# Inverting the gated-DeltaNet matrices: levels up to 32x32 on compact block diagonals, in four groups of 32 TensorE columns; one K-by-K and one K-by-Q product for both directions

**Trace summary.** One profiled execution on the slowest core, in us unless ns is written; L12 is line 12 of the kernel. 1 busy time (PEld: TensorE's weight loads), 2 busy tenths in 40 slices (PEclk: granted clock), 3 DMA queues, 4 the chain that ended last, 5 costly groups with the idle time before them and its releaser, 6 DMA issues. The chain is left out here.

```text
span 3359.6 us, 54895 instructions
## 1 busy us (share of the span) xinstructions
PE 3183.3 (95%) x22530; PEld 2882.3 (86%) x22530; DVE 1307.0 (39%) x2414; ACT 871.5 (26%) x1762; POOL 2088.8 (62%) x2507
## 2 busy tenths in 40 slices
PE   6899999999999999999997999999999999999996
PEld 1489888899998997879986998898999999787996
DVE  1246557552222113442126557557323311345112
ACT  1413334331111213331015234334111122233000
POOL 3284525436666787537877734534678888643886
PEclk9999999999999999999999999999999999999998
DMA  8533423413444222113232322322233222111323
GB/s 321 188 103 95 143 83 107 133 59 121 137 132 132 79 70 65 38 38 106 75 105 74 119 65 68 107 65 68 72 85 86 82 72 77 51 44 32 117 76 110
DMA packets 121995, 319.27 MB, mean 95 GB/s; under 512 B 18256, under 2 KB 27600, under 8 KB 120592
## 3 DMA queue, kind: packets, MB, share of 16 engines
q1 hardware_dynamic: 91008, 263.37, 25.2%
q10 hardware_dynamic: 30736, 52.40, 4.6%
HBM read 302.63 MB, written 13.08 MB: 94 GB/s over the span
## 5 line engine op out<-in xcount | busy, mean ns | idle before, releaser
L465 POOL TENSOR_SCALAR w_hi<-raw 128x256 fp32r<-128x256 f32 x1232 | 1057.9, 884 | 1210.3 <-PE projection L565 732.1
L470 POOL TENSOR_TENSOR w_lo<-raw,w_hi 128x256 fp32r<-128x256 f32 x1232 | 981.0, 827 | 0.0
L563 PE MATMUL projection<-h_hi,w_hi 128*128 128x320 f32 x2304 | 762.3, 331 | 6.9 <-ACTq L1279 4.0
L565 PE MATMUL projection<-h_hi,w_lo 128*128 128x320 f32 x2304 | 715.7, 311 | 0.0
L564 PE MATMUL projection<-h_lo,w_hi 128*128 128x320 f32 x2304 | 715.1, 310 | 0.0
L510 PE MATMUL projection<-h_hi,w_hi 128*128 128x320 f32 x1984 | 616.6, 311 | 20.8 <-POOLq L475 18.6
L511 PE MATMUL projection<-h_lo,w_hi 128*128 128x320 f32 x1984 | 614.0, 309 | 0.0
L512 PE MATMUL projection<-h_hi,w_lo 128*128 128x320 f32 x1984 | 614.0, 309 | 0.0
L563 PEld LDWEIGHTS projection<-h_hi,w_hi 128*128 128x128 f32 x2304 | 436.8, 190 | 52.0 <-issue 48.9
L564 PEld LDWEIGHTS projection<-h_lo,w_hi 128*128 128x128 f32 x2304 | 437.3, 190 | 0.0
L565 PEld LDWEIGHTS projection<-h_hi,w_lo 128*128 128x128 f32 x2304 | 435.6, 189 | 0.0
(11 more groups left out here) (381 smaller groups left out, 4463.2 us busy)
## 6 DMA issues: line engine op xcount, KB each, us to landing
raw<-in_w_stream SPq DMA_DIRECT2D x308, 512.0 KB, 3.6
fill<-in_w_fill SPq DMA_DIRECT2D x256, 256.0 KB, 2.6
work<-in_w_ada SPq DMA_DIRECT2D x64, 512.0 KB, 4.9
work<-rows ACTq DMA_DIRECT2D x32, 320.0 KB, 4.1
xo<-rows ACTq DMA_DIRECT2D x32, 320.0 KB, 4.5
xo<-in_x ACTq DMA_DIRECT2D x1, 5120.0 KB, 16.6
work<-in_x ACTq DMA_DIRECT2D x16, 320.0 KB, 5.0
x_kept<-xo ACTq DMA_DIRECT2D x4, 1280.0 KB, 4.5
```

What stands on the lines that cost most here:

```text
L465: nc.gpsimd.tensor_scalar(w_hi[:, s, cs, :], raw[:, s, cs, :], 1.0, None, ALU.mult).then_inc(split_part, 1)
L470: nc.gpsimd.tensor_tensor(w_lo[:, s, cs, :], raw[:, s, cs, :], w_hi[:, s, cs, :].bitcast(F32), ALU.subtract).then_inc(split_part, 1)
L563: mm(o, w_hi[:, half, c, :], h_hi[:, k, hs], start=(k == 0), stop=False)
L565: last = mm(o, w_lo[:, half, c, :], h_hi[:, k, hs], start=False, stop=(k == KT - 1))
```

**Timings so far.**

- median of 3 runs: 3364.97 us (3364.04 to 3365.09)
- the profiled execution's own time: 3361.37 us
- its span (first to last instruction): 3359.6 us
- PE busy: 3183.3 us, 95% of the span
- DVE, ACT, POOL busy: 1307.0, 871.5, 2088.8 us
- mean granted TensorE clock: 0.984 of full
- one GDN head in layer 0, in layer 1: about 131 us, about 126 us (eight heads in all)

**Computes.**

```python
a = jnp.where(strict, jnp.einsum('bhncd,bhnsd->bhncs', kb, k) * decay, 0.0)   # kb = k * beta
t = lax.linalg.triangular_solve(a + eye, jnp.broadcast_to(eye, a.shape),
                                left_side=True, lower=True, unit_diagonal=True)
u = jnp.einsum('bhncs,bhnsv->bhncv', t, vb)
w = jnp.einsum('bhncs,bhnsk->bhnck', t, kb * jnp.exp(g)[..., None])
qk = jnp.einsum('bhncd,bhnsd->bhncs', q, k) * decay
```

**Change tried.** Levels 0 to 4 no longer work on whole 128x128 tiles. Up to blocks of 32x32 the inverse is block diagonal, so its four blocks per tile are kept side by side as 32 columns (BINV and BINV_T, 160 columns for five tiles, both in `xo` buffer 11). `each_block` forms the product: per tile four matmuls of 32 weight columns with 32 moving columns, group g of the PE columns for block g, 20 matmuls where `each_tile` has 5. KK is masked once, to its four diagonal blocks (`own_group`), and LEVEL stays so through levels 0 to 4; the mask of a level is put on PROD instead. DVE, not ACT, takes PROD out of PSUM, spreads it over four groups and masks it in one instruction. The subtraction and the transpose shrink from 640 to 160 columns. After level 4 DVE spreads BINV and BINV_T into the whole INV and INV_T; levels 5 and 6 are as before.

The product of K with K is formed once; beta is put into the decay instead (DECAY_B takes the place of KB), so kk and qk are two products per head and not four. Cells move: 7 behind kk and qk, two in each of levels 0 to 4, two more after level 4, one each in levels 5 and 6; one is left for `ahead.finish`. A constant of 36 columns is added, and the buffer `cond_t` shares its place with `mul`.

```diff
-        KB, DECAY, KK, QK = [wt(14), xt(14)], [wt(7), wt(15)], [wt(9), xt(12)], [wt(16), xt(13)]
+        DECAY_B, DECAY, KK, QK = [wt(14), xt(14)], [wt(7), wt(15)], [wt(9), xt(12)], [wt(16), xt(13)]
...
@@ PE
+            def each_block(out, lhs, rhs):
+                last = None
+                for t in range(TILES):
+                    for g in range(ROW_GROUPS):
+                        cols = slice(t * P + g * BLOCK, t * P + (g + 1) * BLOCK)
+                        last = mm(out[g * BLOCK:(g + 1) * BLOCK, t * BLOCK:(t + 1) * BLOCK], lhs[:, cols],
+                                  rhs(t), start=True, stop=True)
+                return last
...
-                    for d in range(2):
-                        B.wait("dve", f"kb{d}")
...
-                        B.did(each_tile(wa, wt(1), KB[d]), f"kk{d}")
...
-                        B.did(each_tile(wb, wt(1), wt(0)), f"qk{d}")
-                        ahead.cells(2 + d)
-                    ahead.cells(7)
...
+                    B.did(each_tile(wa, wt(1), wt(1)), "kk")
+                    B.did(each_tile(wb, wt(1), wt(0)), "qk")
+                    ahead.cells(5)
+                    ahead.cells(2)
...
+                    for v in range(SQUARE + 1):
+                        for d in range(2):
+                            B.wait("dve", f"level{d}{v}")
+                            B.did(each_block((wa, wb)[d], LEVEL[d], block_of(BINV[d]) if v else lambda t: block_ident),
+                                  f"ld{d}{v}")
+                        ahead.cells(1)
+                        for d in range(2):
+                            B.wait("dve", f"prod{d}{v}")
+                            B.did(each_block((wa, wb)[d], PROD[d], block_of(BINV_T[d]) if v else lambda t: block_ident),
+                                  f"dldT{d}{v}")
+                        ahead.cells(1)
+                    ahead.cells(2)
+                    for v in range(SQUARE + 1, LEVELS):
...
-                        ahead.cells((0, 2, 1, 1, 1, 1, 2)[v])
+                        ahead.cells(1)
...
@@ DVE
-                        B.did(tt(KB[d], wt(1), row_beta[d], ALU.mult), f"kb{d}")
...
+                        B.link(tt(DECAY_B[d], DECAY[d], row_beta[d], ALU.mult))
+                        B.wait("pe", "kk")
+                        B.link(tt(KK[d], wa[:, 0:TOK], DECAY_B[d], ALU.mult))
...
+                    for v in range(SQUARE + 1):
+                        for d in range(2):
+                            B.wait("pe", f"ld{d}{v}")
+                            B.did(tt(in_groups(PROD[d]), over_groups((wa, wb)[d][:, 0:BLOCKS_W]),
+                                     over_tiles4(lvl[:, 1 - d, v, :]), ALU.mult), f"prod{d}{v}")
+                        if v == SQUARE:
+                            for d in range(2):
+                                blocks(d, v + 1)
+                        for d in range(2):
+                            B.wait("pe", f"dldT{d}{v}")
...
+                            B.link(tt(blocked(BINV_T[d]), was, blocked((wa, wb)[d][:, 0:BLOCKS_W]), ALU.subtract))
+                            if v < SQUARE:
+                                B.link(V.transpose(BINV[d], BINV_T[d]), f"level{d}{v + 1}")
+                            else:
+                                B.link(V.transpose(BINV[d], BINV_T[d]))
+                                B.link(tt(in_groups(INV[d]), over_groups(BINV[d]), own_group, ALU.mult), f"level{d}{v + 1}")
+                    for d in range(2):
+                        B.did(tt(in_groups(INV_T[d]), over_groups(BINV_T[d]), own_group, ALU.mult), f"whole{d}")
```

More of the change, by code:

```diff
@@ L246, in xt, with blocked, over_groups, in_groups @@
             return xo[:, i, :]
[L251 removed]
+        DECAY_B, DECAY, KK, QK = [wt(14), xt(14)], [wt(7), wt(15)], [wt(9), xt(12)], [wt(16), xt(13)]
         INV, INV_T, LEVEL, PROD = [wt(10), xt(14)], [wt(11), xt(15)], [wt(12), xt(9)], [wt(13), wt(15)]
         row_g, row_beta = [wt(5), xt(10)], [wt(6), xt(11)]
+        BINV = [xt(11)[:, 2 * d * BLOCKS_W:(2 * d + 1) * BLOCKS_W] for d in range(2)]
+        BINV_T = [xt(11)[:, (2 * d + 1) * BLOCKS_W:(2 * d + 2) * BLOCKS_W] for d in range(2)]
+        block_ident = con[:, C_BLOCK_ID:C_BLOCK_ID + BLOCK]
+        def blocked(ap):
+            return ap.rearrange("p (t c) -> p t c", c=BLOCK)
+        def over_groups(ap):
+            return blocked(ap).unsqueeze(2).to_broadcast([P, TILES, ROW_GROUPS, BLOCK])
+        def in_groups(ap):
+            return ap.rearrange("p (t g c) -> p t g c", g=ROW_GROUPS, c=BLOCK)
+        def over_tiles4(ap):
+            return ap.rearrange("p (g c) -> p g c", c=BLOCK).unsqueeze(1).to_broadcast([P, TILES, ROW_GROUPS, BLOCK])
+        own_group = con[:, C_BLOCK:C_BLOCK + ROW_GROUPS].unsqueeze(1).unsqueeze(3).to_broadcast(
+            [P, TILES, ROW_GROUPS, BLOCK])
         EG = row_g
@@ L721, in _ @@
                             B.did(each_tile((wa, wb)[d], LEVEL[d], INV[d]), f"ld{d}{v}")
[L722 to L726, removed]
+                        if v < LEVELS - 1:
+                            for d in range(2):
+                                B.wait("act", f"ld taken{d}{v}")
+                                B.wait("dve", f"whole{d}")
+                                B.did(each_tile((wa, wb)[d], INV_T[d], PROD[d]), f"dld{d}{v}")
                         for d in range(2):
                             B.wait("act", f"ld taken{d}{v}")
-                            if SQUARE < v < LEVELS - 1:
+                            if v < LEVELS - 1:
                                 B.wait("dve", f"inv{d}{v}")
                             B.did(each_tile((wa, wb)[d], PROD[d], INV_T[d]), f"dldT{d}{v}")
-                        ahead.cells((0, 2, 1, 1, 1, 1, 2)[v])
+                        ahead.cells(1)
                     for d in range(2):
@@ L1191, in by_columns @@
                             B.did(A(T(out, t), T(src, t), ACT.Copy, scale=colt[:, column, t:t + 1]), label)
-                    for v in range(1, LEVELS):
+                    B.wait("pe", "ld00")
+                    for d in range(2):
+                        by_columns(VB[d], wt(3), 6 * d + 1, f"vb{d}")
+                        B.did(A(EG[d], row_g[d], ACT.Exp), f"eg{d}")
+                    for d in range(2):
+                        B.wait("dve", f"kbg col{d}")
+                        by_columns(KBG[d], wt(2), 6 * d + 3, f"kbg{d}")
+                    for v in range(SQUARE + 1, LEVELS):
                         for d in range(2):
@@ L1637, in _ @@
                     for d in range(2):
-                        blocks(d, 0)
-                        B.link(tt(tiled(INV_T[d]), over_tiles(ident), tiled(LEVEL[d]), ALU.subtract))
+                        B.did(tt(in_groups(LEVEL[d]), in_groups(KK[d]), own_group, ALU.mult), f"level{d}0")
+                    for v in range(SQUARE + 1):
[4 more added lines that the diff above has]
+                        if v == SQUARE:
+                            for d in range(2):
+                                blocks(d, v + 1)
+                        for d in range(2):
+                            B.wait("pe", f"dldT{d}{v}")
+                            was = blocked(BINV_T[d]) if v else block_ident.unsqueeze(1).to_broadcast([P, TILES, BLOCK])
+                            B.link(tt(blocked(BINV_T[d]), was, blocked((wa, wb)[d][:, 0:BLOCKS_W]), ALU.subtract))
[4 more added lines that the diff above has]
+                                B.link(tt(in_groups(INV[d]), over_groups(BINV[d]), own_group, ALU.mult), f"level{d}{v + 1}")
                     for d in range(2):
-                        blocks(d, 1)
-                        B.link(V.transpose(INV[d], INV_T[d]), f"level{d}1")
-                    for v in range(1, LEVELS):
+                        B.did(tt(in_groups(INV_T[d]), over_groups(BINV_T[d]), own_group, ALU.mult), f"whole{d}")
+                    for v in range(SQUARE + 1, LEVELS):
                         if v < LEVELS - 1:
@@ L1654, in _ @@
                             B.link(tt(INV_T[d], INV_T[d], (wa, wb)[d][:, 0:TOK], ALU.subtract),
-                                   f"inverse{d}" if v == LEVELS - 1 else f"level{d}{v + 1}" if v > SQUARE else None)
-                            if v <= SQUARE:
-                                B.link(V.transpose(INV[d], INV_T[d]), f"level{d}{v + 1}")
+                                   f"inverse{d}" if v == LEVELS - 1 else f"level{d}{v + 1}")
                     for d in range(2):
```

23 lines of the change are left out of this document (12 added, 11 removed).

**Effect.** Faster: a run takes 1.6% less time than it did.

The changed kernel takes 3310.43 us (median of 4, 3306.19 to 3312.17) against 3364.51 of the kernel before in the same runs: a ratio of 0.984, 95% interval 0.9824 to 0.9856, so 54 us or 1.6% faster. The forecast was 3298, its likeliest range 3269 to 3318.

What follows compares the result with a forecast made beforehand. PE was taken to bound the kernel, busy 95%. PE's work less waits gave -8.9 us a head in layer 0, -7.8 in layer 1, 66.8 for eight heads; 3361.4 - 66.8 = 3294.6, plus 3.6 gives 3298 us, range 3269 to 3318.

Steps and rivals of the forecast that it cites:

- kk and qk: Products ahead of the levels: 10 full matmuls fewer on PE, -2.22 us a head.
- The small product: Levels 0 to 4 on PE: groups overlap, 30 ns a pass, 0.97 us a pair with change of mode.
- The two rivals of a dear pass: Small products on PE: a 62 ns floor (3344 us, chance 0.14), or groups in series (3415 us, chance 0.07).
- The prediction's rule that a pass costs its 128 columns: Full products on PE: a pass takes its 128 weight or moving columns, whichever is longer, 111 ns.
- Waits in the levels: PE waits for DVE's work on PROD in the levels: about 0.12 us a level, 0.6 a head.
- From level 4 to 5: PE waits for DVE's subtraction (line 1710) at level 5: 1.2 us a head, bounds 0 to 2.5.
- The end of a head: One cell less behind the chain: PE's wait of 1.81 us becomes 2.7, +0.9 a head.
- The clock: Behind the longer wait at a head's end, clock granted at 0.50: +0.5 us a head, bounds 0 to 1.7.
- Instruction supply: PE in the levels: a packet in 2.9 us where the mean was one in 19; named as a risk, unpriced.

Runs made afterwards that it cites:

- one_product_mixed: Changed kernel with ACT's square earlier, one small product per direction at level 0, level 6 masks later, 64-column groups in ld products of levels 1 to 4: 3260.57 us.
- mixed_cols: The changed kernel with two groups of 64 columns in the ld products of levels 0 to 4 alone: 3297.15 us.
- cols64: The changed kernel with two groups of 64 PE columns in each small product instead of four of 32: 3307.71 us.
- three_tiles: The changed kernel with small products of only three of the five tiles, output not the reference's: 3262.5 us in one run.
- inc_levels: The changed kernel with 64 increments of an unused semaphore behind the dldT pair of each of levels 0 to 4: 3733.65 us.
- inc_chain: The changed kernel with 64 increments of an unused semaphore in each of the five steps of the chain over chunks: 3720.59 us.
- one_product_half: As one_product_mixed, but with two groups of 64 columns in the ld products of direction 0 alone: 3263.41 us.

**Why the prediction was right, and where not.**

The time lies 12 us over the forecast, inside its range. The mechanism on PE held; that the number came so near is in part luck, since two errors of opposite sign, the waits and the supply, nearly met.

- **kk and qk**: -17.8 forecast, -17.8 measured alone.
- **The small product.** The groups do stand side by side. A pair without a burst was put at 0.97 us with its change of mode and takes 1.04 (projection loads 0.15 us apart would go on at 651.10; the next cell's second load, 652.29, stands as if its first were at 652.14). A pass starts 8.6 ns after the last, not 7 to 7.5. Over ten pairs this makes a head's work some 0.7 to 1 us more than the sum. The 25 ns of the Trainium skill's "TensorE: Matmul & The Clock Gate" (section "Wait — 56ns, not 53.3ns?") does not hold over all groups; within one group starts are 4 x 8.6 = 34 ns apart, which it does not contradict. The two rivals of a dear pass fall with it. The prediction's rule that a pass costs its 128 columns, 111 ns, is not general: the row of 62 ns has 128 columns of weights too, of 8 rows, with one pass for each transpose. The sum does not rest on it.
- **Waits in the levels**: 4.8 us forecast, no row of PE after the change has a wait of line 613 for DVE. The gaps cover some; one_product_mixed, with 0.3 us of gaps, has but 0.4 for DVE there. The term was too large.
- **From level 4 to 5**: 9.6 us forecast; 3.2 measured, 5.4 without gaps but with longer products (mixed_cols), 0.7 with all products longer (cols64) and 11.3 without gaps and with shorter products (three_tiles). The mechanism is there and shrinks as PE comes later; how much of the 9.6 the gaps alone hide no run here shows.
- **The end of a head**: 7.2 us more forecast, nothing measured. This step failed in its reasoning: the wait was read as DVE's chain against one cell of cover. It is ACT's row behind PE's last cell and moves with that cell. The rows of ACT before the square would have shown it: DVE ended at 743.02 (742.96 and 0.06), ACT's row began at 745.11 when PE's last cell released it, and the square stood third in it.
- **The clock**: 4 us more forecast; the mean granted clock is 0.983 against 0.984 and shows nothing of it.
- **Instruction supply**: 30.9 us, and not in the sum. The prediction named it among what would make it wrong and had the right ratio (a packet in 2.9 us where the mean was one in 19), but set no price, though a level without a gap takes 4.1 us for its 360 instructions. What it left at nothing is how long a packet takes until PE goes on with it, 2.2 to 2.9 us from its start, and that cannot be read from the trace of before, where PE never waited for one.

So: -92.4 for PE's work, about +7 for dearer pairs, +3.2 and +30.9 for the two waits that are there is -51; the two profiled executions differ by 55.2. Of the rest 2.5 us are the waits for the transposes, which are gone; the other 1 to 2 are not settled. Waits put at 25.6 us and measured at 3.2 made up for most of the supply.

What stays open: what sets the time at which a packet is asked for. In the levels of the head shown a transfer starts 0.6 to 2.2 us after PE has entered the packet before, and no run here says why it varies.

**What to carry to other kernels.**

Many small matmuls side by side can be as cheap as their columns and still be too many: count instructions per microsecond of the stretch, and compare with the packets of the instruction queue. Here, by the length of a level that has no gap, 256 in 2.9 us were too many (the change), 256 in 3.5 nearly right (one_product_half), 256 in 4.2 free (mixed_cols), and longer matmuls in half of the products were worth more than the shortest ones in all. A wait that does not change when the work ahead of it does is fed by that work: look at what stands ahead of the releasing instruction in its own queue.

**What was not expected of the hardware.**

- Where PE had run out of instructions, it went on 1.2 to 1.6 us after the next packet of 256 had landed.
- An increment of a semaphore that stands alone on PE costs 150 ns in a row of 64 (384.9 us for 2560 in inc_levels, and starts 150 ns apart in inc_chain too).
- With 32 moving columns, a pass of 64 columns of weights costs 58 ns in its group (cols64) and one of 32 costs 34 ns (the change), so most of the time goes with the columns of weights.
